# One decoder layer on eight cores: gate operations laid out over tiles, merge rows in free state buffers with waits at each use, and the four sample updates of a step issued together

## The edit

- **Gates.** In the second pooling pass the chains of gate operations on ACT and DVE are cut into pieces, and each piece goes to another tile; the matmuls of `decays` and `columns` move from tile 9 to tiles 10 and 12.
- **Sample updates.** A step's four sample updates, two after the projection o and two after z before, are issued together ahead of z. They write four different banks: NUM, one of the two PJ banks (a new use `su`, read by DVE), CU0 and CU1. DVE reads all four after it has masked the scores.
- **Merge rows.** `yTs` changes places with `xr` and `ypS`, so that each lies in state buffers that come free at known steps. The loads wait for just those buffers, and are issued earlier. The last head's remaining matmuls and copies move in between the first gate blocks of the merge, where each bank's wait also stands now. `fg`, the gain of the final norm, is loaded after the loads of the second group of rows and no longer after those of the fifth. DVE waits for the heads' stores ahead of its first use of the second `Cst` buffer and not ahead of the whole merge.

```diff
--- before.py
+++ after.py
...
 N_SET = 5
+N_CU = 116
...
 def place_of(s, t):
...
     place[0] = offs_css
-    yTs = keep("yTs", [128, 16, 512], BF16)
     xr = [keep("xr%d" % i, [128, D]) for i in range(2)]
     ypS = keep("ypS", [128, 8, 512], BF16)
+    yTs = keep("yTs", [128, 16, 512], BF16)
     assert place[0] <= 229376, place[0]
...
             pj(("o", h, c), "A", ("o", h))
+            pj(("su", h, c), "D")
             pj(("z", h, c), "A", ("z", h))
...
     def cu_pos(h, c, dc):
         if dc >= 2:
-            return 132 * h + 2 + 8 * c + dc - 2
-        return 132 * h + dc if c == 0 else 132 * h + 8 * c + dc
...
-    def cus_pos(h, c, dc):
-        return 132 * h + 8 * c - 4 + dc
+            return N_CU * h + 2 + 7 * c + dc - 2
+        return N_CU * h + dc if c == 0 else N_CU * h + 7 * c + dc
...
+    def cus_pos(h, c, r):
...
+        return N_CU * h + 7 * c - 3 + (0, None, 1, 2)[r]
...
     def CH(h, c):
...
-        def cu_bank(n):
-            if n >= 2:
-                e.wait_ge(dve_cu, n - 1)
-            return CU[n % 2]
+        def cu_bank(h, c, dc):
...
+            if dc >= 2:
+                e.wait_ge(dve_cu, cu_pos(h, c, dc - 2) + 1)
+            elif c > 0:
+                e.wait_ge(dve_cu, cus_pos(h, c, dc + 2) + 1)
+            elif h > 0:
+                e.wait_ge(dve_cu, cu_pos(h - 1, 16, dc + 2) + 1)
+            return CU[dc % 2]
...
         def chunk_update(h, c, dc0):
             for dc in range(dc0, dc0 + 2):
-                b = cu_bank(cu_pos(h, c, dc))
+                b = cu_bank(h, c, dc)
                 if c == 0:
...
-        def sample_update(h, c, r0):
+        def sample_update(h, c):
...
             e.wait_ge(act_vm, 4 * h + step_i(c) + 1)
+            if CH(h, c) > 1:
+                e.wait_ge(dve_yln, CH(h, c) - 1)
+            b1 = bank(("su", h, c))
+            e.wait_ge(dve_cu, cu_pos(h, c - 1, 3) + 1)
             d0 = 128 * step_dc(c)
-            for r in range(r0, r0 + 2):
-                b = cu_bank(cus_pos(h, c, r))
-                e.matmul(out=b[:, :], lhsT=kwE[32 * r:32 * r + 32, d0:d0 + 128], rhs=vm[step_i(c) % 2][32 * r:32 * r + 32, :], start=True, stop=True,
-                         tile_position=(32 * r, 0)).then_inc(pe_cu, 1)
+            for r in range(4):
+                ins = e.matmul(out=(NUM, b1, CU[0], CU[1])[r][:, :], lhsT=kwE[32 * r:32 * r + 32, d0:d0 + 128], rhs=vm[step_i(c) % 2][32 * r:32 * r + 32, :],
+                               start=True, stop=True, tile_position=(32 * r, 0))
+                ins.then_inc(pe_pj if r == 1 else pe_cu, 1)
...
         def y_transpose(h, c):
...
             ins.then_inc(pe_nd, 1)
-            if CH(h, c) > 1:
-                e.wait_ge(dve_yln, CH(h, c) - 1)
+            e.wait_ge(dve_cu, cus_pos(h, c, 0) + 1)
             e.matmul(out=NUM[:, :], lhsT=SWT[:, :], rhs=vt[c % 2][:, :], start=True, stop=False)
...
             tokens("o", h, c)
-            sample_update(h, c, 0)
             scores(h, c)
...
                 y_transpose(h, c - 1)
+            sample_update(h, c)
             tokens("z", h, c)
-            sample_update(h, c, 2)
             mlstm(h, c)
...
                     tokens("a", 1, t)
-                if t == 9:
+                if t == 10:
                     decays()
...
                     pool_step(1, t - 1)
-                if t == 9:
+                if t == 12:
                     columns()
...
         def gate_block(what, j, g, dc):
...
+        def first_banks(dc):
...
+            if dc == 0:
+                e.wait_ge(act_pj, pj_free[P3_FIRST - 1][1])
+                e.wait_ge(dve_pj, pj_read(("su", NH - 1, 16)))
+            if dc == 1:
+                y_transpose(NH - 1, 16)
+                e.wait_ge(dve_cu, N_CU * NH)
+            if dc == 2:
+                e.wait_ge(dve_yln, 16 * NH)
+                e.wait_ge(dve_ylnE, NH)
...
+        def last_head(dc):
...
+            if dc == 0:
+                chunk_update(NH - 1, 16, 2)
+            if dc == 1:
+                y_transpose(NH - 1, 0)
...
         def merge(j, i, g):
             for dc in range(4):
+                if j == 0 and i == 0:
+                    first_banks(dc)
                 gate_block("gp", j, g, dc)
+                if j == 0 and i == 0:
+                    last_head(dc)
                 banks = [bank(("bp", j, p, dc)) for p in parts_of(g)]
...
                 head_chunk(h, c)
-        chunk_update(NH - 1, 16, 2)
-        y_transpose(NH - 1, 16)
-        y_transpose(NH - 1, 0)
-        e.wait_ge(act_pj, pj_free[P3_FIRST - 1][1])
-        e.wait_ge(dve_cu, 132 * NH)
-        e.wait_ge(dve_ylnE, NH)
         for i, g in enumerate(MERGE_ORDER):
...
         def gate_logs():
...
             e.activation(out=lfR[:, :], in_=lfR[:, :], func=AF.Exp).then_inc(act_ef, 1)
...
+        def gate_logs_2():
             e.wait_ge(act_ef, 1)
...
-        def gate_exps():
+        def gate_exp_decays():
             e.wait_ge(dve_dec, 1)
             e.activation(out=dec[:, :], in_=dec[:, :], func=AF.Exp).then_inc(act_dec, 1)
...
+        def gate_exp_weights():
             e.wait_ge(dve_w, 1)
             e.activation(out=G3[0:4, :], in_=igR[:, :], func=AF.Exp, bias=LNK, scale=1.0).then_inc(act_w, 1)
...
+        def gate_exp_thresholds():
             e.wait_ge(dve_thr, 1)
...
                     gate_logs()
-                if t == 5:
-                    gate_exps()
+                if t == 2:
+                    gate_logs_2()
+                if t == 7:
+                    gate_exp_decays()
+                if t == 8:
+                    gate_exp_weights()
+                if t == 9:
+                    gate_exp_thresholds()
                 if t < 17:
...
                         pj_evac(key, e.activation(out=tg[u % 2][:, 0:n], in_=bank_of(key)[:, 0:n], func=AF.Tanh, scale=0.5))
+                        if u == 0:
+                            y_out_T(NH - 1, 16)
+                            gate_norm_E(NH - 1)
+                        if u == 1:
+                            y_out_T(NH - 1, 0)
...
         def output(i, t):
...
                 head_chunk(h, c)
-        y_out_T(NH - 1, 16)
-        gate_norm_E(NH - 1)
-        y_out_T(NH - 1, 0)
         for i, g in enumerate(MERGE_ORDER):
...
             e.tensor_tensor_scan(out=nbR[:, :], data0=rmR[:, :], data1=lfR[:, :], initial=0.0, op0=ALU.mult, op1=ALU.add).then_inc(*own.up())
...
+        def gate_lasts():
             e.wait_ge(own.sem, own.n)
...
             e.tensor_copy(out=by_quarter(nbl), in_=by_sample(nbR)[:, :, :, 3]).then_inc(*own.up())
...
+        def gate_tops():
             e.wait_ge(own.sem, own.n)
...
             e.tensor_tensor(out=dec[:, :], in0=mprev[:, :], in1=mx[:, :], op=ALU.subtract).then_inc(dve_dec, 1)
+            e.tensor_tensor(out=mnew[:, 17:33], in0=mx[:, 17:33], in1=nbl[:, 17:33], op=ALU.subtract).then_inc(dve_mnew, 1)
...
+        def gate_weights():
             e.tensor_tensor(out=by_chunk(igR), in0=by_chunk(igR), in1=mx[:, 1:17].unsqueeze(2).to_broadcast([4, 16, 128]), op=ALU.subtract).then_inc(*own.up())
...
             e.tensor_tensor(out=by_meta(igR), in0=by_meta(igR), in1=mx[:, 0:1].to_broadcast([4, 16]), op=ALU.subtract).then_inc(dve_w, 1)
...
+        def gate_thresholds():
             e.tensor_tensor(out=by_chunk(lfR), in0=by_chunk(nbR), in1=mx[:, 1:17].unsqueeze(2).to_broadcast([4, 16, 128]), op=ALU.subtract).then_inc(*own.up())
...
             e.tensor_tensor(out=by_meta(lfR), in0=by_meta(nbR), in1=mx[:, 0:1].to_broadcast([4, 16]), op=ALU.subtract).then_inc(dve_thr, 1)
-            e.tensor_tensor(out=mnew[:, 17:33], in0=mx[:, 17:33], in1=nbl[:, 17:33], op=ALU.subtract).then_inc(dve_mnew, 1)
...
         def gate_decays():
...
-        def gate_columns():
+        def gate_spread():
             e.wait_ge(pe_decb, 1)
             e.tensor_copy(out=decb[:, :], in_=ST[:, 0:132]).then_inc(dve_decb, 1)
...
+        def gate_columns():
             e.wait_ge(pe_wcol, 1)
...
                 if c == 0:
-                    e.tensor_copy(out=cst[:, dc, :], in_=CU[n % 2][:, :]).then_inc(dve_cu, 1)
+                    e.tensor_copy(out=cst[:, dc, :], in_=CU[dc % 2][:, :]).then_inc(dve_cu, 1)
                 else:
-                    e.scalar_tensor_tensor(out=cst[:, dc, :], in0=cst[:, dc, :], scalar=decb[:, 4 * c + h:4 * c + h + 1], in1=CU[n % 2][:, :],
+                    e.scalar_tensor_tensor(out=cst[:, dc, :], in0=cst[:, dc, :], scalar=decb[:, 4 * c + h:4 * c + h + 1], in1=CU[dc % 2][:, :],
                                            op0=ALU.mult, op1=ALU.add).then_inc(dve_cu, 1)
...
-        def sample_state(h, c, r0):
+        def sample_state(h, c):
             cst = Css[(CH(h, c) - 1) % NSC]
+            key = ("su", h, c)
             e.wait_ge(pool_cs, CH(h, c))
-            for r in range(r0, r0 + 2):
-                n = cus_pos(h, c, r)
-                e.wait_ge(pe_cu, n + 1)
+            for r in range(4):
+                if r == 1:
```

(54 more changed lines are left out.)

## What the kernel has to compute

```python
def mlstm_chunk(carry, inp):                   # per head, chunk of tokens
    C, n, m = carry
    ...
    num = jnp.einsum('bhts,bhsv->bhtv', s, v) + w_inter[..., None] * jnp.einsum('bhtd,bhdv->bhtv', q, C)
    ...
    h = num / jnp.maximum(jnp.abs(den), jnp.exp(-m_t))[..., None]
    m_new = m_t[..., -1]
    w_state = jnp.exp(b[..., -1:] - b + ig - m_new[..., None])
    decay = jnp.exp(b[..., -1] + m - m_new)
    kw = k * w_state[..., None]
    C_new = decay[..., None, None] * C + jnp.einsum('bhsd,bhsv->bhdv', kw, v)
    ...

def hybrid_layer(x, pos0, n_lead, pool_buf, C, n, m, ...):
    hn = rmsnorm(x, norm_g)
    a_pool, z_pool, q, k, v, o, z_m, i_pre, f_pre, g_pool, g_mlstm = split_projection(hn @ w_in)
    y_pool = multiscale_pool(pool_buf, a_pool, pos0, w_pool, pool_scale) * jax.nn.silu(z_pool)
    ig = (i_pre.astype(f32) + gb[:N_HEADS]).transpose(0, 2, 1)
    lf = jax.nn.log_sigmoid(f_pre.astype(f32) + gb[N_HEADS:]).transpose(0, 2, 1)
    (C_new, n_new, m_new), h = mlstm_scan(qh, kh, vh, ig, lf, state, n_lead)
    ...
    y_mlstm = jax.nn.sigmoid(o) * h.astype(x.dtype) * jax.nn.silu(z_m)
    u = (jax.nn.sigmoid(g_pool) * jnp.einsum('btp,pd->btd', y_pool, w_branch_pool)
         + jax.nn.sigmoid(g_mlstm) * jnp.einsum('btm,md->btd', y_mlstm, w_branch_mlstm))
    x_out = x + jnp.einsum('btd,de->bte', u, w_out)
```

## Where the time went without the edit

| | us |
| --- | --- |
| time, median of 3 runs (lowest to highest) | 1509.44 (1508.78 to 1514.28) |
| the profiled execution's own time | 1508.76 |
| its span on the slowest core | 1507.2 |
| PE busy | 1407.2 (93%) |
| DVE busy | 740.8 (49%) |
| ACT busy | 665.6 (44%) |
| POOL (GpSimd) busy | 411.3 (27%) |
| DMA queues, share of the 16 engines' span | 42.6% and 18.2% |
| PE's share of the chain that ended last | 84% |

### Profiler output for the unedited kernel

One profiled execution on the slowest core, in us unless ns is written; L12 is line 12 of the kernel. 1 busy time (PEld: TensorE's weight loads), 2 busy tenths in 40 slices (PEclk: granted clock), 3 DMA queues, 4 the chain that ended last, 5 costly groups with the idle time before them and its releaser, 6 DMA issues.

```text
span 1507.2 us, 27993 instructions; the slowest of 8 cores (1495.3 to 1507.2 us)
## 1 busy us (share of the span) xinstructions
PE 1407.2 (93%) x8392; PEld 654.0 (43%) x8392; DVE 740.8 (49%) x1472; ACT 665.6 (44%) x1283; POOL 411.3 (27%) x390
## 2 busy tenths in 40 slices
PE   4688699999999999999999999999987999799996
PEld 2344354444444444444444444444433445344452
DVE  2342522567665556665655773756751222124425
ACT  3445313556565555664656555566540111112112
POOL 3111001334343444443443533543440000000001
PEclk9899889999999999999999999999988999899998
DMA  9696015355766589666686874875787236725406
GB/s 181 147 200 111 17 70 105 112 182 176 181 204 184 150 227 240 184 189 179 176 202 192 234 183 146 220 212 177 226 210 165 85 91 149 176 84 199 157 25 204
DMA packets 135995, 246.90 MB, mean 164 GB/s; under 512 B 9099, under 2 KB 48907, under 8 KB 135834
## 3 DMA queue, kind: packets, MB, share of 16 engines
q1 hardware_dynamic: 95758, 205.70, 42.6%
q0 software_dynamic: 40096, 39.41, 18.2%
HBM read 191.11 MB, written 94.11 MB: 189 GB/s over the span
## 4 chain that ended last, share of the span: by engine, by line
PE 84%; DMA 6%; DVE 4%; issue 3%; ACT 2%; SPq 1%; POOL 1%; DVEq 0%; ACTq 0%; POOLq 0%
PE PJ L570 30%; PE PJ L586 7%; PE CU L630 4%; PE NUM L694 3%; PE CU L638 3%; PE CU L877 3%; PE PJ L877 3%; PE PJ L850 2%; PE NUM L850 2%; PE CU L850 2%; PE SN L877 2%; PE CU L802 1%; PE ST L675 1%; PE SN L714 1%; PE CU L570 1%
## 5 line engine op out<-in xcount | busy, mean ns | idle before, releaser
L570 PE MATMUL PJ<-ring,hnT 128*128 128x512 bf16 x2256 | 522.4, 379 | 2.6 <-ACT GE L961 2.6
L570 PEld LDWEIGHTS PJ<-ring,hnT 128*128 128x128 bf16 x2256 | 216.6, 98 | 250.0 <-issue 7.7
L1286 DVE SCALAR_TENSOR_TENSOR Css<-Css,decb,CU 128x512 f32<-128x512 f32 x256 | 180.0, 745 | 124.1 <-PE CU L638 124.1
L1276 DVE SCALAR_TENSOR_TENSOR Cst<-Cst,decb,CU 128x512 f32<-128x512 f32 x256 | 179.9, 744 | 114.0 <-PE CU L630 112.2
L1532 POOL TENSOR_SCALAR to<-to 128x512 f32<-128x512 f32 x64 | 95.4, 1491 | 303.6 <-ACT to L961 303.6
L1035 ACT ACTIVATE Cbf<-Cst,decb 128x512 bf16<-128x512 f32 x256 | 170.3, 714 | 7.8 <-DVE Cst L1274 5.4
L1077 ACT ACTIVATE GR<-zs,sm 128x512 f32<-128x512 f32 x64 | 46.2, 722 | 233.4 <-POOL sm L1539 233.4
L1515 POOL CAST Csb<-Css 128x2048 bf16<-128x2048 f32 x64 | 120.8, 1887 | 3.0 <-DMA Css<-sC 3.0
L586 PE MATMUL PJ<-hnT,ring 128*128 128x512 bf16 x512 | 113.8, 379 | 0.2 <-ACT qT L961 0.2
L1535 POOL TENSOR_TENSOR zs<-to,zs 128x512 f32<-128x512 f32 x64 | 81.4, 1272 | 43.1 <-ACT zs L961 43.1
L1506 POOL TENSOR_SCALAR rs<-ss 128x1 f32<-128x1 f32 (+1 forms) x34 | 6.6, 194 | 289.9 <-ACT sqy L1152 204.9
(11 more groups left out here) (298 smaller groups left out, 2062.9 us busy)
## 6 DMA issues: line engine op xcount, KB each, us to landing
Css<-sC SPq DMA_DIRECT2D x64, 1024.0 KB, 9.1
C_s<-Css SPq DMA_DIRECT2D x64, 1024.0 KB, 5.8
ring<-w_in POOLq DMA_DIRECT2D x28, 1024.0 KB, 14.0
yTs<-ysp SPq DMA_DIRECT2D x32, 512.0 KB, 6.1
xt<-xp SPq DMA_DIRECT2D x16, 512.0 KB, 7.8
ysp<-yTb SPq DMA_DIRECT2D x16, 512.0 KB, 4.0
ypS<-ypsp SPq DMA_DIRECT2D x32, 256.0 KB, 4.0
xr<-xp SPq DMA_DIRECT2D x16, 512.0 KB, 5.4
```

The costliest lines, as they stand in the source:

```text
L570: ins = e.matmul(out=b[:, :], lhsT=hnT[:, kc, c0:c1], rhs=w[:, kc, :], start=(kc == 0), stop=(kc == 7))
L1276: e.scalar_tensor_tensor(out=cst[:, dc, :], in0=cst[:, dc, :], scalar=decb[:, 4 * c + h:4 * c + h + 1], in1=CU[n % 2][:, :], op0=ALU.mult, ...
L1286: e.scalar_tensor_tensor(out=cst[:, r, :], in0=cst[:, r, :], scalar=decb[:, dcol:dcol + 1], in1=CU[n % 2][:, :], op0=ALU.mult, op1=ALU.add ...
```

## Expected

TensorE, busy 93% of the span and in order, was taken to bound the kernel; the terms -13, -17, -12 and -12 sum to -54, so 1455 us, 8 in 10 between 1440 and 1475.

## Timing with the edit

The kernel now needs 1.4% less time.

The changed kernel takes 1490.15 us (median of 4 runs, lowest 1489.12) against 1510.26 us: ratio 0.986, 95% interval 0.9835 to 0.9886. It is 20 us faster. The forecast was 1455 us, 55 us faster, so 35 us of the expected gain are missing. The profiled execution of the changed kernel took 1489.27 us; its slowest core is core 3, the one of before was core 7. In some executions the cores of one die run at a lower granted clock and take longer (one of the four of the changed kernel took 1695.56 us, with one die at 0.81); a median or highest time can hold such a run, the ratios leave them out, and spans and steps are read from undisturbed cores.

What follows compares the result with a forecast made beforehand.

Steps and rivals of the forecast that it cites:

- Gates laid out over tiles: Pooling, 148 to 180 us: spreading gate chains over tiles removes most of 13.6 us idle and some 4 us slow clock: -13.
- Start of the merge: 1114 to 1154 us, TensorE idle 15.2 us: yTs loads issued about 20 us earlier, gate blocks cover last head's tail: -17.
- the late load of the final norm's gain: Second half of the merge: 9.0 us wait for VectorE, itself behind the load of fg, and 0.74 clock after it: -12.
- Steps of the heads: 64 steps: four updates together shed 0.33 us each, z's bank wait costs up to 0.5 us; 0.2 us net, -12.

## Review

### Why the prediction was wrong

The prediction said 1455 us, the kernel took 1490.15, and the direction was right. The error lies in one term of four. A step is one of the 64 rounds of the heads, in which TensorE makes the projections k, v, o and z and the state updates.

- **Gates laid out over tiles, forecast -13 us.** The part up to the heads got 11.0 us shorter. Between 148 and 180 us TensorE stood still for 13.6 of 32 us before and for 6.6 after. Right.
- **Start of the merge, forecast -17 us, and the late load of the final norm's gain, -12 us.** The part behind the heads got 31.0 us shorter on the slowest cores and 26.9 us on core 3 in both kernels, against 29 forecast. The first matmuls on `yTs` moved from 35.9 to 20.3 us behind the heads' last read of sample states, with the clock full instead of half; the wait of 9.0 us for VectorE vanished. Right in sum; no run parts the two.
- **Steps of the heads, forecast -12 us: this step failed.** The heads got 22.5 us longer. The sample updates alone, put into the kernel before, made its heads 22.3 us longer and the whole 1528.68 us against 1508.04; put back into pairs in the changed kernel, they left heads of 839.4 us, the old length. That is the 35 us by which the forecast missed.

The main cause is the bank that z takes, with ScalarE late at it. The sample updates became one more user of the two PSUM banks `PJ` between o and z, so z waits until ScalarE has read o and no longer until it has read v. The trace shows 34.7 us of such waits, 0.54 us in each of 64 steps, and the two edits that bring the read of o and z closer together took 36.4 us off the heads. The prediction named this wait and its size ("up to 0.5 us"), and then wrote most of it off, since VectorE would get free earlier and pull ScalarE's queue forward: of the 0.33 us a step that it expected TensorE to save it still counted 0.2 us. Both the size and the relief were wrong.

First, the size. The prediction compared the end of ScalarE's read with the start of z. But z starts 0.25 us after that read ends, in each of the 64 steps. In the step of the kernel before that it used, the read ended at 620.04 us and z had started at 619.58: with the 0.25 us that makes a wait of 0.71 us, an estimate from these times. Measured in a step of the changed kernel, z starts 1.03 us after the four updates (617.37 to 618.40 us) where these need 0.33 us: 0.70 us lost.

Second, the relief. ScalarE began to read o 2.50 us after o's start, against 2.48 us before. VectorE did come to its small operations earlier, but while GpSimd multiplied `zs`, and one of them, 0.215 us before, took 1.278 us in the median and ended with GpSimd's multiply. NUM's statistics, which start the chain over GpSimd's root to ScalarE, had to stand behind it. With the small operations moved behind the statistics the heads shrank by 20.6 us, and z still waited 26.8 us in sum. With ScalarE reading o ahead of two casts, and nothing else edited, the waits shown ahead of z fell to 2.0 us and the heads shrank by 18.8 us. With both edits the heads lost 36.4 us and the kernel took 1454.14 us.

The saving itself was put rightly, as far as the traces show. Two updates together hold TensorE for 0.33 us to the start of the next matmul; in the four steps of the kernel with both edits in which the bank had long been free, four updates held it for 0.33 us as well (1083.91 to 1084.24 us). In its other 60 steps z still starts 0.25 us after the read of o ends, mostly 0.56 us after the updates, so that even there the bank keeps 0.23 us a step. No run took that rest away. The sum of the heads closes with measured lengths: the kernel with both edits stands 13.9 us below the 838.8 us of the kernel before, the changed kernel 36.4 us above the one with both edits, and -13.9 and +36.4 is +22.5 us.

On the Trainium skill's page "SBUF — State Buffer", section "SBUF: two separate sides", a VectorE operation with two SBUF inputs, or in a 2-port mode, and a GpSimd operation that reads SBUF exclude each other, and the one that starts second "fully blocks". The trace agrees: the operation with two inputs in SBUF lasted 1.24 us instead of 0.21 and ended within 0.01 us of GpSimd's, while one whose second input is in PSUM ran inside GpSimd's multiply in 0.21 us (612.16 us in the kernel before).

On the Trainium skill's page "TensorE: Matmul & The Clock Gate", section "The cost: per-tile semaphore tail", each semaphore increment of tiled matmuls adds about 26 ns to their end. The start of the next matmul shows no such cost here: it comes 0.33 us after two updates with two increments and 0.33 us after four with four.

### What to carry to other kernels

When a new use is put into a rotation of banks, write down for every later use whose read it now waits for, and when that read ends in the trace; add the time from the end of the read to the start of the waiting matmul (0.25 us here), and take that wait in full until a trace shows that the reader comes earlier. Times that the profile calls "issue" can still be such a wait: compare the start with the reader's end over many steps. When an engine gets free earlier, look at what its neighbours run at the new time: here a one-column operation of VectorE, moved by under a microsecond, met a 1.27 us multiply of GpSimd and held up the longest chain of the step. A wait that closes a loop over several engines may have to be opened in two places; here 18.8 and 20.6 us came from one place each, and 36.4 from both.

### What the runs showed of the hardware that I had not expected

- A TensorE matmul that waits for ScalarE's read of a PSUM bank starts 0.25 us after the read ends: in 64 of 64 steps of the changed kernel, and in 60 of 64 with both edits, where the profile put the idle time down to no engine.
- Four matmuls of 32 rows each in four row groups, into four banks, hold TensorE for 0.33 us to the next matmul, as two do (four steps of the kernel with both edits).
- A VectorE operation on one column of 128 x 1 f32 with both inputs in SBUF takes 0.21 us by itself and up to 1.3 us beside a GpSimd multiply of 128 x 512 f32 (1.27 us). A copy of 128 x 4 f32 into bf16, with one input, was held in the same way: 0.17 us in the kernel before, 1.08 us in the last step of the changed one. Reads of PSUM (the statistics of NUM, 0.70 us) were not held.
- Which operation is held depends on tenths of a microsecond: with o read first it was no longer L1422 but the one ahead of it (1.10 us), with the same end and the same delay of the statistics.
- In the profile the hold is shown as busy time of the operation, not as a wait: VectorE's busy time rose from 740.8 to 809.4 us with the same 1472 instructions. A median that grows by that much without a change of shape is the sign to look for.
